# Scale by rows in the first stage, adaptive sums dealt out anew, masks one unit ahead

### What does this kernel compute?

```python
def _ada(cond, w, b):
    m = jax.nn.silu(cond) @ w + b          # w: 1024 x 6144 per layer
    return jnp.split(m, 6, axis=-1)

for i in range(2):
    sh1, sc1, gt1, sh2, sc2, gt2 = _ada(c, ada_w[i], ada_b[i])
    hin = rms_norm(h, norm_mix_w[i]) * (1.0 + sc1) + sh1
    # layer 0 alone: hcin = rms_norm(hc, ...) * (1.0 + csc1) + csh1, from _ada(c_ctx, ...)
    # layer 0: p = hin @ w_in -> q, k, v (convolution of 5 taps, silu), z, and 32 gate columns
    #          beta = sigmoid(gates), g = -exp(a_log) * softplus(gates + dt_bias)
    #          chunked delta rule in both directions, readout @ w_out
    # layer 1: pooled means over windows of 2, 4, 8, 16, a linear map per group
    h = h + gt1 * y
    x = rms_norm(h, norm_ffn_w[i]) * (1.0 + sc2) + sh2
    h = h + gt2 * ((silu(dw_conv(x @ w_gate) + conv_b) * (x @ w_up)) @ w_down)
```

### Which lines change?

The scale of the first stage is made as two rows (condition and context condition stationary, 256 weight columns moving), copied by ScalarE and turned back into columns by matmuls of one row pair; its loads have a semaphore each, and the first two stand ahead of weight units 0 and 1. The gate weights are cut to 32 columns; the cuts of units 0 to 2 move. The late sums' places change from 52 before the chain and 28 in it to 40, 16, and 24 in the first feed-forward layer. The gates' summing matmuls move from slot 2 to slot 3. A mask is added one unit ahead of its product instead of two.

```diff
-LATE0 = KT + 44
+LATE0, LATE1 = 40, 56
@@ build: buffers of the late sums in the feed-forward stage
+        astf = [put(f"astf{i}", D) for i in range(NSTG)]
+        ROW_AT = [3 * HALF, 4 * HALF, 6 * HALF, 6 * HALF + 2 * P]
+        stage = lambda n: (astg if n < LATE0 else astc if n < LATE1 else astf)[n % NSTG]
         def late_load(eng, n):
             need(eng, a_used, n - NSTG + 1)
-            eng.dma_start((astg if n < LATE0 else astc)[n % NSTG][:, :], ada_t[KT + n]).then_inc(a_loaded[n % NSTG], 16)
+            eng.dma_start(stage(n)[:, :], ada_t[KT + n]).then_inc(a_loaded[n % NSTG], 16)
@@ gates_pe
-            if (v, i) == (2, 2):
+            if (v, i) == (3, 1):
@@ proj_first_pe
             for k in range(KT):
+                if k == 1:
+                    columns(2)
+                    columns(3)
                 pe.wait_ge(n_lo, k + 1)
@@ chain_load
+            if n > 1 and CHAIN[n - 2] in REST_U:
+                sp.wait_ge(s_["vn_made"], 2 * (n - 1))
@@ chain_pool
-            pool.wait_ge(c_loaded[r], loaded(n))
             if u not in REST_U:
+                pool.wait_ge(c_loaded[r], loaded(n))
@@ ffn_dve, behind the convolution of step j
+                if L == 0:
+                    late_dve(dve, LATE1 + j)
@@ places of the late sums
-        late_slot = lambda v: range(0, KT) if v == 0 else range(KT + 5 * (v - 2), min(KT + 5 * (v - 1), LATE0)) if 2 <= v < 11 else range(0)
-        LATE_N = [1, 1, 2, 2, 0, 1, 1, 2, 3, 4, 4, 3, 1, 1, 2]
+        LATE_V = [0, 0, 0] + [5] * 8 + [0] * 7
+        late_slot = lambda v: range(sum(LATE_V[:v]), sum(LATE_V[:v + 1]))
+        LATE_N = [0, 0, 0, 2, 1, 1, 1, 1, 3, 3, 3, 1, 0, 0, 0]
@@ SyncE, start
-            load_unit(sp, 0)
-            load_unit(sp, 1)
             for i in range(KT // 2):
+                if i == 2:
+                    load_unit(sp, 0)
+                    load_unit(sp, 1)
                 sp.dma_start(adac[i][:, :]...).then_inc(adac_loaded[i], 16)
@@ SyncE, first feed-forward layer
             for i in range(NDN):
                 down_load(sp, i)
+            for n in range(LATE1, LATE1 + NSTG):
+                late_load(sp, n)
             for i in range(NGU, P_GU[0] + FT):
                 pair_load(sp, i)
+                if LATE1 + NSTG + i - NGU < NLATE:
+                    late_load(sp, LATE1 + NSTG + i - NGU)
@@ VectorE, stage one
-            for k in range(3):
-                scaled(k)
+            scaled(0)
             scales(0)
+            scaled(1)
+            for u in range(2):
+                cut_lo(dve, u)
...
-                if k + 3 < KT:
-                    scaled(k + 3)
-                if k == 1:
+                if k + 2 < KT:
+                    scaled(k + 2)
+                if k == 2:
                     scales(1)
             def prep_event(u):
                 if u:
                     nt_dve(dve, u - 1)
-                else:
-                    mask_dve(dve, 1)
-                if u + 2 < NU:
-                    mask_dve(dve, u + 2)
+                if u + 1 < NU:
+                    mask_dve(dve, u + 1)
@@ TensorE, stage one
-            for m in range(KT):
-                pe.wait_ge(adac_loaded[m // 4], 32)
+            def rows(i):
+                pe.wait_ge(adac_loaded[i], 16)
                 for k in range(KT):
-                    o = k * 2 * P + (m % 2) * P
-                    mm = pe.matmul(ps[:, (6 + m // 4) * HALF + 2 * (m % 4):(6 + m // 4) * HALF + 2 * (m % 4) + 2], adac[m // 2][:, o:o + P], sc(C_SILU + 2 * k, 2),
-                                   start=k == 0, stop=k == KT - 1)
-                if m % 4 == 3:
+                    mm = pe.matmul(ps[0:2, ROW_AT[i]:ROW_AT[i] + 2 * P], sc(C_SILU + 2 * k, 2), adac[i][:, 2 * P * k:2 * P * (k + 1)], start=k == 0, stop=k == KT - 1)
+                mm.then_inc(ada_rows, 1)
+            def columns(i):
+                pe.wait_ge(ada_copied, i + 1)
+                for m in (2 * i, 2 * i + 1):
+                    o = 7 * HALF + 2 * m
+                    mm = pe.matmul(ps[:, o:o + 2], mrow[:, m * P:(m + 1) * P], ident[0:2, 0:2], start=True, stop=True)
+                if i % 2:
                     mm.then_inc(ada_made, 1)
-            proj_first_pe(pe)
+            rows(0)
+            rows(1)
+            columns(0)
+            columns(1)
+            rows(2)
+            rows(3)
+            proj_first_pe(pe, columns)
```

More of the change, by code:

```diff
@@ L235, in build @@
         adac = [sb(f"adac{i}", 2 * D, a + 8 * KB * o) for i, (a, o) in enumerate([(at + 2 * KT * TC, o) for at in (px_at, half_at) for o in range(2)])]
-        assert 16 * KB <= 2 * KT * TC and 20 * KB <= 2 * KT * TC
+        mrow = sb("mrow", D, px_at + 2 * KT * TC + 16 * KB, parts=2)
+        assert 20 * KB <= 2 * KT * TC
+        G0 = 32
+        gw_at = ny_end + 3 * 4 * TC
+        gwh, gwl = sb("gates_hi", KT * G0, gw_at, F32R), sb("gates_lo", KT * G0, gw_at + 4 * KT * G0, F32R)
         xsv = xs[:, :].rearrange("p (k t) -> p k t", k=KT)
@@ L342, in build @@
         small_loaded, const_loaded, rows_loaded = sem("small_loaded"), sem("const_loaded"), sem("rows_loaded")
-        x_loaded, ada_loaded, adac_loaded = ([sem(f"{n}{i}") for i in range(m)] for n, m in (("x_loaded", KT // 2), ("ada_loaded", 3), ("adac_loaded", 2)))
+        x_loaded, ada_loaded, adac_loaded = ([sem(f"{n}{i}") for i in range(m)] for n, m in (("x_loaded", KT // 2), ("ada_loaded", 3), ("adac_loaded", KT // 2)))
         x_copied, x_turned = sem("x_copied"), sem("x_turned")
@@ L346, in build @@
             "squares", "summed", "rstd", "sums_read", "scaled", "modulated", "masked", "hi", "cut", "window"))
-        ada_silu, ada_made, mods_self, mods_done = (sem(x) for x in ("ada_silu", "ada_made", "mods_self", "mods_done"))
+        ada_silu, ada_made, ada_rows, ada_copied, mods_self, mods_done = (sem(x) for x in ("ada_silu", "ada_made", "ada_rows", "ada_copied", "mods_self", "mods_done"))
         w_loaded = [sem(f"w_loaded{i}") for i in range(2)]
@@ L370, in load_unit @@
             sp.dma_start(wraw[u % 2][:, :], w_units[u]).then_inc(w_loaded[u % 2], 16)
+        wide_cut = lambda t, u: t[:, :] if u else t[:, :].rearrange("p (k c) -> p k c", k=KT)[:, :, 0:G0]
+        narrow = lambda t: t[:, :].rearrange("p (k c) -> p k c", k=KT)
         def cut_hi(act, u):
             act.wait_ge(w_loaded[u % 2], 16 * (u // 2 + 1))
-            need(act, p_made, 3 * (u - 1))
-            act.activation(wh[u % 2][:, :], wraw[u % 2][:, :], ACT.Copy).then_inc(w_hi, 1)
+            if u > 2:
+                act.wait_ge(p_made, 3 * (u - 1))
+            act.activation(wh[u % 2][:, :] if u else narrow(gwh), wide_cut(wraw[u % 2], u), ACT.Copy).then_inc(w_hi, 1)
         def cut_lo(eng, u):
             eng.wait_ge(w_hi, u + 1)
-            eng.tensor_tensor(wl[u % 2][:, :], wraw[u % 2][:, :], wh[u % 2][:, :].bitcast(F32), ALU.subtract).then_inc(w_lo, 1)
+            hi, lo = (wh[u % 2][:, :], wl[u % 2][:, :]) if u else (narrow(gwh), narrow(gwl))
+            eng.tensor_tensor(lo, wide_cut(wraw[u % 2], u), hi.bitcast(F32), ALU.subtract).then_inc(w_lo, 1)
+        stage = lambda n: (astg if n < LATE0 else astc if n < LATE1 else astf)[n % NSTG]
         def late_load(eng, n):
             need(eng, a_used, n - NSTG + 1)
-            eng.dma_start((astg if n < LATE0 else astc)[n % NSTG][:, :], ada_t[KT + n]).then_inc(a_loaded[n % NSTG], 16)
+            eng.dma_start(stage(n)[:, :], ada_t[KT + n]).then_inc(a_loaded[n % NSTG], 16)
         def late_dve(dve, n):
             dve.wait_ge(a_loaded[n % NSTG], 16 * (n // NSTG + 1))
-            t = (astg if n < LATE0 else astc)[n % NSTG]
+            t = stage(n)
             dve.tensor_tensor_reduce(t[:, :], t[:, :], srow[:, :], 1.0, 0.0, ALU.mult, ALU.add, sc(C_ML + n)).then_inc(a_used, 1)
@@ L481, in build, with proj_first_pe @@
         FIRST_G, FIRST_V = 7, 13
-        def proj_first_pe(pe):
+        def proj_first_pe(pe, columns):
             pe.wait_ge(w_lo, 2)
             for k in range(KT):
+                if k == 1:
+                    columns(2)
+                    columns(3)
                 pe.wait_ge(n_lo, k + 1)
@@ L488, in proj_first_pe @@
                     for i, (o, w) in enumerate(PIECES):
-                        for n, (wt, lo) in enumerate(((wh, 0), (wh, 1), (wl, 0))):
+                        for n, (wt, lo) in enumerate(((gwh, 0), (gwh, 1), (gwl, 0)) if v == 0 else ((wh[1], 0), (wh[1], 1), (wl[1], 0))):
                             x = (pxlv if lo else pxhv)[:, k, o:o + w]
-                            mm = pe.matmul(bank(3 * v + i, w), wt[v][:, k * P:(k + 1) * P], x, start=k == 0 and n == 0, stop=k == KT - 1 and n == 2)
+                            m = P if v else G0
+                            mm = pe.matmul(ps[0:m, (3 * v + i) * HALF:(3 * v + i) * HALF + w], wt[:, k * m:(k + 1) * m], x, start=k == 0 and n == 0, stop=k == KT - 1 and n == 2)
                         if k == KT - 1:
@@ L520, in proj_act @@
         def proj_act(act, v):
```

(80 more changed lines are left out.)

4 lines of the change are left out of this document (2 added, 2 removed).

### What did one profiled run look like?

How to read it: one execution, slowest core, us unless ns; L and a number is a source line. 1 busy time by engine, 2 the same in 40 slices (tenths; PEclk the granted TensorE clock), 3 DMA queues, 4 the chain that set the end, 5 groups by cost and what they waited for, 6 DMA issues and landing times.

```text
span 1093.3 us, 15952 instructions; the slowest of 8 cores (1065.5 to 1093.3 us)
## 1 busy us (share of the span) xinstructions
PE 934.6 (85%) x6238; PEld 875.3 (80%) x6238; DVE 665.2 (61%) x1188; ACT 442.3 (40%) x840; POOL 77.7 (7%) x85
## 2 busy tenths in 40 slices
PE   1699689999978687965898998599789999779998
PEld 0399578888867686854898998599679999679998
DVE  3857898998855796993888996455233220433320
ACT  2435337687535743314466676442211110121100
POOL 0300101221200000101010000000000000000000
PEclk9959889999988888987899999799889999879999
DMA  8911736776597777895676676781897719638823
GB/s 276 324 44 52 238 116 223 230 262 195 170 250 209 216 200 247 278 270 130 196 226 165 192 226 196 216 279 56 295 359 257 259 67 346 269 116 300 278 107 126
DMA packets 147122, 231.15 MB, mean 211 GB/s; under 512 B 51631, under 2 KB 103975, under 8 KB 144999
## 3 DMA queue, kind: packets, MB, share of 16 engines
q1 hardware_dynamic: 144743, 221.74, 63.4%
q10 hardware_dynamic: 2304, 8.39, 2.5%
HBM read 204.70 MB, written 25.39 MB: 210 GB/s over the span
## 4 chain that ended last, share of the span: by engine, by line
PE 54%; DVE 16%; DMA 13%; SPq 10%; issue 4%; ACT 2%; DVEq 0%; ACTq 0%
PE ps L508 13%; PE ps L1142 8%; PE ps L1146 8%; PE ps L1155 8%; SPq L728 4%; PE ps L1623 2%; DMA decay<-gc_scratch 2%; DMA adac<-ada_c_in 2%; PE ps L1649 2%; PE ps L944 2%; PE ps L518 2%; DMA invt_scratch<-invtb 2%; DMA invt_scratch<-invt 2%; DMA astc<-ada_t_in 1%; SPq L832 1%
## 5 line engine op out<-in xcount | busy, mean ns | idle before, releaser
L508 PE MATMUL ps<-pxh,wh 128*128 128x446 f32 (+1 forms) x360 | 141.6, 393 | 3.2 <-POOL wl L379 3.2
L508 PE MATMUL ps<-pxl,wh 128*128 128x446 f32 (+1 forms) x360 | 134.0, 372 | 0.0
L508 PE MATMUL ps<-pxh,wl 128*128 128x446 f32 (+1 forms) x360 | 133.7, 371 | 0.0
L596 DVE SCALAR_TENSOR_TENSOR acc<-pad,small,acc 128x1332 f32<-128x1332 f32 x64 | 123.0, 1923 | 1.9
L1142 PE MATMUL ps<-wide,wgu 128*128 128x148 f32 (+1 forms) x704 | 94.8, 290 | 9.9 <-DVE wide L1126 9.9
L1142 PEld LDWEIGHTS ps<-wide,wgu 128*128 128x128 f32 x704 | 90.3, 197 | 10.5 <-DVE wide L1126 10.5
L1146 PE MATMUL ps<-wide,wgu 128*128 128x148 f32 (+1 forms) x704 | 92.1, 284 | 0.0
L1146 PEld LDWEIGHTS ps<-wide,wgu 128*128 128x128 f32 x704 | 88.3, 194 | 0.0
L1155 PE MATMUL ps<-hid,wdn 128*128 128x148 f32 (+1 forms) x704 | 84.1, 282 | 1.0 <-issue 1.0
L1155 PEld LDWEIGHTS ps<-hid,wdn 128*128 128x128 f32 x704 | 83.7, 191 | 1.4 <-issue 1.4
L1185 DVE TENSOR_SCALAR facc<-fpad,small 128x148 f32<-128x148 f32 (+1 forms) x44 | 12.9, 292 | 115.6 <-ACT fpad L1165 115.6
(11 more groups left out here) (248 smaller groups left out, 1756.8 us busy)
## 6 DMA issues: line engine op xcount, KB each, us to landing
wgu<-w_units_in SPq DMA_DIRECT2D x49, 1024.0 KB, 5.5
astg<-ada_t_in SPq DMA_DIRECT2D x52, 512.0 KB, 6.0
wdn<-w_down_in SPq DMA_DIRECT2D x16, 1408.0 KB, 8.7
k<-k_scratch SPq DMA_DIRECT2D x30, 512.0 KB, 6.2
astc<-ada_t_in SPq DMA_DIRECT2D x28, 512.0 KB, 8.1
wraw<-w_units_in SPq DMA_DIRECT2D x17, 512.0 KB, 7.9
wqb<-w_units_in ACTq DMA_DIRECT2D x16, 512.0 KB, 11.1
decay<-gc_scratch SPq DMA_DIRECT2D x15, 512.0 KB, 7.3
```

The source lines that it names most:

```text
L508: mm = pe.matmul(out, wt[v % 2][:, k * P:(k + 1) * P], x, start=k == 0 and n == 0, stop=k == KT - 1 and n == 2)
L596: ins = dve.scalar_tensor_tensor(a[:, :], p_[:, j:j + CV], conv_tap(kv, h, j), a[:, :], ALU.mult, ALU.add)
```

### How long did it take before?

| what | number |
|---|---|
| the profiled execution's own time | 1095.4 us |
| its span, slowest of 8 cores (others 1065.5 to 1085.0) | 1093.3 us |
| TensorE matmul busy | 934.6 us (85%) |
| VectorE busy | 665.2 us (61%) |
| ScalarE busy | 442.3 us (40%) |
| one late sum, L390, 52 of them before the chain, 28 in it | 1.22 us median |
| VectorE idle ahead of the late sums, for their loads | 17.6 us (astg), 28.7 us (astc) |
| weight pair of the feed-forward layers, 1024 KB, issue to landing | 5.5 us median |
| 0 to 55.7 us: DMA share, granted clock | 0.95, 0.97 |
| 55.7 to 83.0 us: DMA share, granted clock | 0.10, 0.50 |
| 112.7 to 143.0 us: TensorE busy, granted clock | 17.1 of 30.3 us, 0.74 |
| 804 to 894 us (first feed-forward layer, gate and up): TensorE busy, traffic | 88.9 of 90 us, 233 GB/s |

### What happened to the run time?

The kernel now needs 2.5% more time.

The changed kernel takes 1132.64 us (median of 4 runs, 1125.89 to 1171.38) against 1096.91 us of the kernel before; over the undisturbed runs (1125.89 and 1126.94 us) the ratio is 1.025, with a 95% interval of 1.0175 to 1.0325. On a second chip it takes 1115.19 us against 1095.32 us, ratio 1.016 (1.005 to 1.027). So it is slower, by 1.6 to 2.5%, where 0.6% faster was forecast.

What follows compares the result with a forecast made beforehand. It saw three waits of TensorE and VectorE up to the projections, then late weight pairs in the first feed-forward layer: 1095 - 45 us gains + 38 us loss = 1088 us, range 1062 to 1114.

Steps and rivals of the forecast that it cites:

- The mechanism: First feed-forward layer: a late sum's load waits for its buffer, so a weight pair goes out after VectorE's sum two steps earlier.
- the size of the loss, 38 us: First feed-forward layer: 5.9 us a step instead of 4.03, 1.9 us more over 20 steps, 38 us lost.
- the main sum: Whole kernel: 1095 us before, minus 45 us of gains, plus 38 us of loss, giving 1088 us.
- The forecast round of two steps: First feed-forward layer: sum done at 5.1 us, two issues, about 6 us to landing; nearly 12 us for two steps.
- way to slower: First feed-forward layer: gaps lower TensorE's clock, 6.5 us a step, half some gains lost, 1108 us; slower by over 0.5%: 0.31.
- the likeliest case: Whole kernel: the predicted 1088 us, with 5.9 us a step in the first feed-forward layer.
- The gains, forecast as 45 us: Ahead of the first feed-forward layer: first stage, slot 0 sums and gates, masks, and shorter chain, together about 45 us.
- First stage, 14 us forecast: Up to the first projection: scale as 32 matmuls of 256 columns, first scaled tile about 10 us earlier; 14 us counted.
- Eight sums out of slot 0 and the gate matmuls later: Before the chain: sums delay VectorE's gate arithmetic and TensorE stands 10.0 us; moving them gains 10 to 13 us.
- masks one unit ahead: Preparation slots: a mask one unit ahead instead of two gives each decay-row load a unit's time; some 8 us.
- Twelve sums fewer in the chain: Chain: twelve sums fewer at 1.2 us each, with waits for their loads, some 12 us gained.

### Why was the prediction wrong?

**Main cause.** The changed kernel is 1.6 to 2.5% slower because its 22 gate and up steps in the first feed-forward layer take 148 us instead of 92, more than the 36 us that it wins before. With the 24 late sums of that layer and their loads left out the steps take 91.8 us and the kernel is 3.5% faster than before (1056.9 against 1095.3 us); with these sums alone moved into the layer of the old kernel, the steps took 147.0 us on a core that ran at its usual pace behind them. So these sums and their loads, where they stand, are the whole of the loss in the layer.

**The mechanism was forecast.** The prediction said that a late sum's load, issued by SyncE between two weight pairs, waits for a buffer that VectorE frees only at the end of a step, so that a pair goes out less than two steps ahead instead of five. The trace shows it in single instructions: sum ends at 793.11 us, its successor's load goes out at 793.14, the pair at 793.52, and TensorE stands until 799.42. With the load of the sum three pairs later in the queue, all else the same, the steps took 105.5 us: 43 of the 56 us are order. With a bare wait in the place of the load, and neither sums nor loads, they took 103.3 us.

**The step that failed: the size of the loss, 38 us.** It came from a step of 5.9 us instead of 4.03 us, and held only the time in which TensorE waits; measured are 6.7 us a step and 56 us. The waiting was sized about right: on core 0 of the second chip's profile TensorE is idle 38.9 us in the steps (149.4 less 110.5) against 2.0 us before, 37 us more, and 42 us more on core 0 of the first profile. Left out of the main sum was that TensorE runs slower behind a long gap. The eight gate matmuls of a step, 2.18 us in nearly every step before the change, took 3.71 to 4.32 us behind eight of the 14 waits for a pair on that core, all of these waits 2.9 to 4.4 us long; behind five others, of 0.4 to 3.0 us, they took 2.28 us, and behind one of 2.0 us 3.00 us. The same 352 matmuls are busy 110.5 us instead of 90.7, and the granted clock of the stretch falls from 0.98 to 0.87. That is 20 us more, 14 of them in the gate matmuls behind nine of those waits, and 37 + 20 = 57 us is what this core lost. The Trainium skill, "TensorE: Matmul & The Clock Gate", "HAM oscillation — how this bites in real kernels", describes a loop in which every wait for a DMA sends the array back to the low clock, so that each tile starts cold. This case's trace agrees for the long waits, with 3.71 us behind one of 4.07 us, and not for the short ones, with 2.28 us behind one of 1.39 us.

The 37 and the 20 us divide TensorE's time, and not the cause, since the slow matmuls lie in the loop that ends with the next pair. The forecast round of two steps was nearly 12 us: 5.1 us to the end of the sum, two issues, about 6 us to landing. Measured are 13.5 us (148.1 over 11). In the round from 786.63 to 799.42 us the sum ended 6.5 us in, because its gate matmuls took 3.65 us; the pair was issued 0.4 us later and landed in 5.9 us. Over the steps of core 0 a pair took 7.2 us in the median to land. So two sizes in the round were too low: the end of the sum behind slow gate matmuls, 6.5 us for 5.1, and the landing, 7.2 us for 6. In the old kernel with the sums moved in, nine steps in a row without slow gate matmuls took 6.1 us each, at a landing of 6.7 us, close to the 5.9 us forecast; six steps with three slow bursts and a landing of 8.0 us took 7.4 us each. No run separates the two. The prediction named the lower clock, as its way to slower with 1108 us and 6.5 us a step, but kept it out of the likeliest case.

**Traffic, which the sum had not.** The placement also has 1.5 MB a step to load. In the changed kernel the waits hide it (DMA share 0.64), and once the order is mended it sets the pace: DMA share 0.97, 328 GB/s, 105.5 us against 91.8 without those sums and loads. About 14 us of the 56 were not won back by the order. That they are the bytes and not the work on VectorE rests on the full DMA engines and the waits for pairs; no run had the sums without their loads. The Trainium skill, "DMA: Bandwidth & Descriptors", "Where 436 GB/s comes from", puts the HBM limit of one core at about 358 GB/s. The mended layer is near it, with 328 to 341 GB/s in its 10 us slices up to 845 us and the DMA engines full, but the slice from 845 to 855 us moved 386 GB/s, above it.

**The gains, forecast as 45 us, were 36 us.**
- First stage, 14 us forecast for forming the scale with wide instead of two-column matmuls: 13.4 us. The rows form the first half of the scale in 7.1 us, and the first projection starts at 67.0 instead of 80.4 us. (The 128 matmuls that the forecast counted for the old way are 64, with two records each; its 27.3 us are right.)
- Eight sums out of slot 0 and the gate matmuls later, 10 to 13 us forecast, and masks one unit ahead, 8 us forecast: together 12.8 us from the start of unit 2 to the chain, where 18 to 21 were forecast. The wait of TensorE for the gates (10.0 us on core 5, 11.2 us on core 0) is gone. The masks gave little: VectorE's wait for decay rows on core 0 fell from 39.2 to 14.4 us, but TensorE's wait for the products went from 17.6 to 22.9 us, and the stretch from the first to the last decay product is only 2 us shorter (138.0 to 135.8 us on core 0). The wait moved, and this term was too high; as no run changed the masks alone, its own size stays open.
- Not in the sum: weight unit 2 still stands behind four loads of late sums in SyncE's order, ScalarE waited 14.1 us for it, and 3.0 us of the first stage's gain were gone when unit 2 began.
- Twelve sums fewer in the chain, 12 us forecast: 269.5 to 257.4 us, 12.1 us by the medians of start and end, 9.3 us by the median of each core's own time. With 24 sums fewer in the chain of the old kernel it was 16.2 us shorter, so that the twelve account for about 8 us (an estimate). With 13.4, -3.0 and 12.8 the 12.1 make 35.3 us at the output projection.

The loss was 18 us larger and the gains about 10 us smaller than forecast. Together that is 28 us; the ratio of 1.016 on the second chip puts the kernel about 25 us over the forecast of 1088 us. The undisturbed runs of the first chip, 1126 us, lie 38 us over it, 12 of them from the two cores named below.

**What stays open.** In the first profile the cores 0 and 1 took 211 us behind the steps, where others took 193. Core 0 is the slowest there, with 1124.1 us; without these 17 us core 7, with 1112.1 us, would be, so that about 12 us of the 1125.9 come from this. From 880 to 960 us the granted clock of these two was 0.81 and 0.79, that of cores 2 to 5 was 0.93 to 0.98. The same kernel on another chip took 192 to 196 us on all cores, so that this time does not come with every execution of the kernel; what sets it was not tried.

### What carries over to other kernels?

In a queue that issues in program order, a wait placed between two prefetches takes their depth: count, for each load, the step whose end it waits for, against the step that needs the load behind it, and place it so that its buffer is free long before its turn. One position later was worth 37 us here, three positions 43 us. Price a long gap on TensorE at more than its length: behind gaps of 3.4 to 4.4 us the next eight matmuls took 1.5 to 2.1 us longer on the second chip's core 0, behind gaps of 0.4 to 1.4 us only 0.1 us longer. Add the bytes of a step against the rate at which the DMA engines are full, before filling a stage that looks idle on VectorE.

### What did the runs show of the hardware?

- In the first profile of the changed kernel the granted clock of core 0 stood at 0.81 in each 20 us slice from 920 to 960 and from 1000 to 1040 us, between the two levels 1.2 and 2.4 GHz, while core 7 stood at 1.00 in the same slices. Core 1 had 0.81 from 920 to 940 us, and cores 2 and 3 of the same die 1.00, with TensorE busy throughout on all four. In 20 us cores 0 and 1 have 134 records of matmuls there and cores 2 and 3 have 161. Core 0, then core 2, then core 0 later:

```profile
920.00:940.00 20.00, 20.00 (x134) 20.00 (x134) 1.12 (x3) 0.98 (x3) 0.00 (x0) 0.81 0.86 299
...
920.00:940.00 20.00, 20.00 (x161) 20.00 (x160) 1.12 (x3) 0.98 (x3) 0.00 (x0) 1.00 1.02 346
...
1060.00:1080.00 20.00, 20.00 (x182) 20.00 (x181) 6.46 (x22) 3.69 (x11) 0.00 (x0) 1.00 0.36 133
```

- The Trainium skill, "TensorE: Matmul & The Clock Gate", "Seeing it yourself", puts a limit of 13/16 on a whole die once three of its cores run dense matmuls. The level agrees with the 0.81 here; its reach does not, as two of four equally busy cores of the die had it and two had not, and this measurement decides for this run.
- The busy share does not tell the clock. The old scale (64 matmuls with two moving columns, 27.3 us, busy throughout) ran at a granted clock of 0.50, the level of 1.2 GHz, behind a wait of 3.8 us; the new one (32 matmuls with 256 moving columns) ran its first half at 1.00, 2.4 GHz, right behind the sums of squares, and its second at 0.80 in the mean, behind a wait of 1.4 us, 15.8 us together.
